# Down products of six FFN thirds as seven block products, with their weight sums made in two projections

## The edit

In the six thirds of `DOWN_WINO`, six of a third's chunks are taken as three pairs, and the down product of two blocks of rows, a pair of chunks and two slabs is made of seven block products. The seventh chunk (and the eighth of third 0) stays a plain product, added in the same banks. VectorE makes differences of `act` (into parts of K and V that are free then), ScalarE copies three partial results out of PSUM at half scale, GpSimd adds these to `h`, and VectorE adds the banks to `h` as before. The sums of weights (`ds`) are units of their own, four for each third. The first time, VectorE makes them in the projections of passes 0 and 2 from a copy of the raw unit that is loaded for this alone (`mkd`): eight pairs of units, two behind each of the first four `qk` units. Bank roles of all such groups come from one table (`BANK_ROLES`). Cut to its core:

```diff
+DOWN_WINO = ((2, 0, 1), (2, 0, 2), (3, 0, 1), (3, 0, 2), (NPASS - 1, 1, 0), (NPASS - 1, 1, 1))
+DOWN_MADE = {0: (0, (1, 2)), 2: (1, (0, 1))}
+PAIRED = 3
...
+    if (n, w, T) in DOWN_WINO:
+        own = {P2: (0, 0), P5: (1, 1), P4: (1, 0), P3: (0, 1)}
+        return [(2 * g + own[p][0], own[p][1]) for g, p in group_order(4) if p in own]
...
+def bank_roles():
+
+    roles, own, j, before = {}, 1, [0, 0], None
+    for third in WINO_THIRDS:
+        if before not in DOWN_WINO:
+            j = [0, 0]
+            own = 1 if third[2] == 0 else 1 - own
+        groups = [("gu", third, g) for g in range(nch_of(third[2]))]
+        if third in DOWN_WINO:
+            groups += [("dn", third, g) for g in range(4)]
+        for x in groups:
+            base, k = 3 * own, j[own]
+            roles[x] = base + (k + 1) % 3, base + (k + 2) % 3, base + k % 3
+            j[own] += 1
+            own = 1 - own
+        before = third
+    return roles
 
...
+def down_made(n, u):
+
+    return DOWN_MADE[n][0], DOWN_MADE[n][1][u // 4], u % 4
...
-        stream.extend((n, "dn", w, T, mp) for mp in range(4))
+        for mp in range(4):
+            stream.append((n, "dn", w, T, mp))
+            if (n, w, T) in DOWN_WINO:
+                stream.append((n, "ds", w, T, mp))
 
     def project(n, job):
-        stream.extend((n, "qk", i) for i in range(7))
+        for i in range(7):
+            stream.append((n, "qk", i))
+            for u in range(2 * i, 2 * i + 2):
+                if n in DOWN_MADE and u < 8:
+                    w, T, mp = down_made(n, u)
+                    stream.extend(((n, "mkd", w, T, mp), (n, "ds", w, T, mp)))
         stream.extend((n, "v", i) for i in range(3))
...
+    if name[1] == "mkd":
+        return PLACE[(name[0], "ds") + name[2:]]
...
+        if kind in ("dn", "ds") and (n, args[0], args[1]) in DOWN_WINO:
+            return s_dn, hd_at(n, args[0], args[1], 2 * args[2], 1)
...
-        if not made(V):
+        if not made(V) and STREAM[V][1] != "mkd":
...
+            for g, p in group_order(4) if (n, w, T) in DOWN_WINO else ():
+                i = (nch_of(T) + g) % 2
+                if p == P1:
+                    ahead(n, "dn", w, T, g)
+                if p == P2:
+                    pool.wait_ge(s_e1, e_at(n, w, T, g))
+                    pool.wait_ge(s_hd, hd_at(n, w, T, 2 * g, 0))
+                    pool.tensor_tensor(out=h[n % 2][:, 2 * g, slab(0)], in0=h[n % 2][:, 2 * g, slab(0)],
+                                       in1=c1_all[i], op=ALU.add).then_inc(s_hp, 1)
+                if p == P5:
+                    pool.wait_ge(s_e3, e_at(n, w, T, g))
+                    pool.wait_ge(s_hd, hd_at(n, w, T, 2 * g + 1, 1))
+                    pool.tensor_tensor(out=h[n % 2][:, 2 * g + 1, slab(1)],
+                                       in0=h[n % 2][:, 2 * g + 1, slab(1)],
+                                       in1=c3[i], op=ALU.add).then_inc(s_hp, 1)
+                if p == P4:
+                    pool.wait_ge(s_e2, e_at(n, w, T, g))
+                    pool.wait_ge(s_hd, hd_at(n, w, T, 2 * g + 1, 0))
+                    pool.tensor_tensor(out=h[n % 2][:, 2 * g + 1, slab(0)],
+                                       in0=h[n % 2][:, 2 * g + 1, slab(0)],
+                                       in1=c2[i], op=ALU.add).then_inc(s_hp, 1)
+            for mp in range(4 if (n, w, T) not in DOWN_WINO else 0):
...
+        def down_wino(n, w, T):
+
+            nch, c0 = nch_of(T), THIRDS[T][0]
+            single, t = range(2 * PAIRED, nch), td_before(n, w, T)
+            for g, p in group_order(4):
+                r = unit(n, "dn", w, T, g)[:, 0:2 * nch * 128].rearrange("p (a c n) -> p a c n", a=2, c=nch)
+                if p in (P6, P7, P5, P3):
+                    own = unit(n, "ds", w, T, g)[:, 0:512 * PAIRED].rearrange(
+                        "p (a q n) -> p a q n", a=4, q=PAIRED)
+                kb, ka, kd = BANK_ROLES["dn", (n, w, T), g]
+                if p == P1:
+                    take(kb, s_hd, hd_at(n, w, T, 2 * g, 1))
+                    for q in range(PAIRED):
+                        if g == 0:
+                            pe.wait_ge(s_act, group_at(n, w, c0 + 2 * q, 0))
+                        mm = pe.matmul(ps[kb], lhsT=r[:, 0, 2 * q, :], rhs=act_b[:, 4 * q, :],
+                                       start=(q == 0), stop=False, skip_group_check=True)
+                    mm.then_inc(s_dq, 1)
+                if p == P2:
+                    take(ka, s_hd, hd_at(n, w, T, 2 * g, 0))
+                    for q in range(PAIRED):
+                        if g == 0:
+                            pe.wait_ge(s_act, group_at(n, w, c0 + 2 * q + 1, 0))
+                        pe.matmul(ps[ka], lhsT=r[:, 0, 2 * q + 1, :], rhs=act_b[:, 4 * q + 2, :],
+                                  start=(q == 0), stop=False, skip_group_check=True)
+                    for c in single:
+                        if g == 0:
+                            pe.wait_ge(s_act, group_at(n, w, c0 + c, 0))
+                        mm = pe.matmul(ps[ka], lhsT=r[:, 0, c, :], rhs=act_b[:, 2 * c, :], start=False,
+                                       stop=(c == nch - 1), skip_group_check=True)
+                    mm.then_inc(s_dn, 1)
+                if p == P6:
+                    pe.wait_ge(s_e1, e_at(n, w, T, g))
+                    if g == 0:
+                        pe.wait_ge(s_td, t + 4 * PAIRED)
+                    for q in range(PAIRED):
+                        mm = pe.matmul(ps[kb], lhsT=own[:, 0, q, :], rhs=down_T(PAIRED + q), start=False,
+                                       stop=False, skip_group_check=True)
+                    mm.then_inc(s_dq, 1)
+                if p == P7:
+                    take(kd, s_hd, hd_at(n, w, T, 2 * g + 1, 0))
+                    for q in range(PAIRED):
+                        pe.matmul(ps[kd], lhsT=own[:, 1, q, :], rhs=down_T(2 * PAIRED + q), start=(q == 0),
+                                  stop=False, skip_group_check=True)
+                    for c in single:
+                        if g == 0:
+                            pe.wait_ge(s_act, group_at(n, w, c0 + c, 1))
+                        mm = pe.matmul(ps[kd], lhsT=r[:, 1, c, :], rhs=act_b[:, 2 * c + 1, :], start=False,
+                                       stop=False, skip_group_check=True)
+                    mm.then_inc(s_dq, 1)
+                if p == P5:
+                    pe.wait_ge(s_e2, e_at(n, w, T, g))
+                    for q in range(PAIRED):
+                        mm = pe.matmul(ps[kb], lhsT=own[:, 2, q, :], rhs=down_T(q), start=False,
+                                       stop=False, skip_group_check=True)
+                    mm.then_inc(s_dn, 1)
+                if p == P4:
+                    pe.wait_ge(s_e3, e_at(n, w, T, g))
+                    for q in range(PAIRED):
+                        pe.matmul(ps[kd], lhsT=r[:, 1, 2 * q + 1, :], rhs=down_T(3 * PAIRED + q),
+                                  start=False, stop=False, skip_group_check=True)
+                    if g == 0:
+                        pe.wait_ge(s_td, t + 4 * PAIRED + len(single))
+                    for c in single:
+                        mm = pe.matmul(ps[kd], lhsT=r[:, 1, c, :], rhs=down_T(4 * PAIRED + c - single[0]),
+                                       start=False, stop=(c == nch - 1), skip_group_check=True)
+                    mm.then_inc(s_dn, 1)
+                if p == P3:
+                    pe.wait_ge(s_hd, hd_at(n, w, T, 2 * g + 1, 1))
+                    for q in range(PAIRED):
+                        pe.matmul(ps[kb], lhsT=own[:, 3, q, :], rhs=act_b[:, 4 * q + 3, :], start=False,
+                                  stop=False, skip_group_check=True)
+                    for c in single:
+                        mm = pe.matmul(ps[kb], lhsT=r[:, 0, c, :], rhs=act_b[:, 2 * c + 1, :], start=False,
+                                       stop=(c == nch - 1), skip_group_check=True)
+                    mm.then_inc(s_dn, 1)
...
+                if (n, gi // 2, 2) in DOWN_WINO:
+                    act.wait_ge(s_hp, hp_until(n, gi // 2, 2))
...
+            own = WINO_THIRDS.index((n, w, T))
+            if own > 0 and WINO_THIRDS[own - 1] in DOWN_WINO:
+                act.wait_ge(s_hp, hp_until(*WINO_THIRDS[own - 1]))
...
+        def down_wino(n, w, T):
+
+            nch, acts = nch_of(T), ffn_at(n, w) * 44 + THIRDS[T][0] * 2
+            for g, p in group_order(4):
+                i, e = (nch + g) % 2, e_at(n, w, T, g)
+                kb, ka, kd = BANK_ROLES["dn", (n, w, T), g]
+                if p == P1:
+                    if g < 2:
+                        act.wait_ge(s_act, acts + 2 * (nch - 2 + g) + 1)
+                    else:
+                        act.wait_ge(s_hp, hp_at(n, w, T, g - 2, P2))
+                    act.wait_ge(s_dq, dq_at(n, w, T, g, P1))
+                    act.activation(out=c1[i], in_=ps[kb], func=AF.Copy, scale=0.5).then_inc(s_e1, 1)
```

(124 more changed lines are left out.)

## The program it belongs to

```python
h = h + 0.5 * swiglu_ffn(rms_norm(h, ffn1_norm), ffn1_w_gu, ffn1_w_down)
u = rms_norm(h, mix_norm)
qa, ka, va, qb, kb, vb = split(u @ w_in)
ya = chunk_band_attention(rms(qa), rms(ka), va, 8, a_bias, None)
yb = chunk_band_attention(rms(qb), rms(kb), vb, 2, b_alibi, b_sinks)
ga, gb = split(sigmoid(u @ w_gate))
h = h + (ga * (ya @ w_proj_a) + gb * (yb @ w_proj_b)) @ w_out
h = h + 0.5 * swiglu_ffn(rms_norm(h, ffn2_norm), ffn2_w_gu, ffn2_w_down)
h = h + sigmoid(rms_norm(h, ple_norm) @ w_ple_gate) * (p @ w_ple_proj)
# swiglu_ffn(x) = (silu(x @ w_g) * (x @ w_u)) @ w_down
```

## The kernel as it stood

| | |
|---|---|
| three runs before | 2850.11, 3170.65 and 3319.12 us |
| profiled execution: its time | 2851.18 us |
| its span (slowest core; all: 2842.9 to 2850.1) | 2850.1 us |
| TensorE busy | 2814.3 us (99%), 14332 matmuls |
| VectorE busy | 1572.0 us (55%) |
| ScalarE busy | 1329.6 us (47%) |
| GpSimd busy | 550.5 us (19%) |
| chain that ended last, by engine | TensorE 88%, ScalarE 6%, issue 3% |
| granted TensorE clock, lowest core | 0.997 |
| bytes of DMA, one core | 366.57 MB |

### Its profile

How to read it: one execution, slowest core, us unless ns; L and a number is a source line. 1 busy time by engine, 2 the same in 40 slices (tenths; PEclk the granted TensorE clock), 3 DMA queues, 4 the chain that set the end, 5 groups by cost and what they waited for, 6 DMA issues and landing times.

```text
span 2850.1 us, 49572 instructions; the slowest of 8 cores (2842.9 to 2850.1 us)
## 1 busy us (share of the span) xinstructions
PE 2814.3 (99%) x14332; PEld 1268.4 (45%) x14332; DVE 1572.0 (55%) x2561; ACT 1329.6 (47%) x2129; POOL 550.5 (19%) x507
## 2 busy tenths in 40 slices
PE   7999999999999999999999999999999999999999
PEld 3444454444444444444445444444444444444444
DVE  3346646653566656665663545566565355547455
ACT  2122366643766553443346665254335667434234
POOL 0022100332032331420020032151011123231003
PEclk9999999999999999999999999999999999999999
DMA  9973733364285666344442112534443211225443
GB/s 206 245 163 104 182 94 110 118 146 130 60 208 143 168 163 190 132 144 133 149 133 82 60 60 67 193 118 135 147 141 103 75 60 60 68 81 178 137 141 115
DMA packets 101485, 366.57 MB, mean 129 GB/s; under 512 B 11760, under 2 KB 11760, under 8 KB 100976
## 3 DMA queue, kind: packets, MB, share of 16 engines
q1 hardware_dynamic: 79360, 284.22, 30.0%
q0 software_dynamic: 21872, 79.18, 14.3%
HBM read 325.61 MB, written 91.75 MB: 146 GB/s over the span
## 4 chain that ended last, share of the span: by engine, by line
PE 88%; ACT 6%; issue 3%; DVE 1%; DMA 1%; POOL 1%; ACTq 0%; SPq 0%; DVEq 0%; POOLq 0%
PE ps L886 23%; PE ps L916 19%; PE ps L1091 7%; PE ps L1114 4%; PE ps L1099 3%; PE ps L1133 3%; PE ps L970 3%; PE ps L977 2%; PE ps L982 2%; PE ps L958 2%; PE ps L951 2%; PE ps L965 2%; PE ps L1033 2%; PE ps L944 2%; PE ps L904 2%
## 5 line engine op out<-in xcount | busy, mean ns | idle before, releaser
L886 PE MATMUL ps<-sb_xn,sb_ring 128*128 128x512 bf16 x3008 | 680.1, 381 | 5.9 <-DMA sb_ring<-w 5.5
L916 PE MATMUL ps<-sb_act,sb_ring 128*128 128x512 bf16 x2532 | 564.7, 379 | 0.0
L886 PEld LDWEIGHTS ps<-sb_xn,sb_ring 128*128 128x128 bf16 x3008 | 283.2, 98 | 360.0 <-issue 40.1
L1601 DVE SCALAR_TENSOR_TENSOR sb_h<-ps,sb_h 128x512 f32<-128x512 f32 x384 | 261.2, 689 | 262.3 <-PE ps L916 261.5
L916 PEld LDWEIGHTS ps<-sb_act,sb_ring 128*128 128x128 bf16 x2532 | 242.0, 98 | 295.2 <-issue 11.2
L709 POOL TENSOR_TENSOR sb_rstd<-sb_rstd,sb_P 128x512 f32<-128x512 f32 x144 | 189.6, 1327 | 623.7 <-ACT sb_P L1188 621.4
L1379 ACT ACTIVATE sb_P<-ps 128x1024 bf16<-128x1024 f32 (+1 forms) x208 | 207.2, 996 | 215.4 <-PE ps L1033 211.9
L1091 PE MATMUL ps<-sb_xn,sb_ring 128*128 128x512 bf16 x1024 | 231.5, 379 | 0.9 <-ACT sb_th L1429 0.9
L1007 PE MATMUL ps<-sb_xn,sb_ring 128*128 128x512 bf16 x832 | 195.9, 379 | 0.0
L1443 DVE SCALAR_TENSOR_TENSOR sb_xn<-sb_h,sb_gains,sb_rstd 128x512 bf16<-128x512 f32 x228 | 171.0, 776 | 28.5 <-ACT sb_rstd L1209 28.5
L1682 DVE SCALAR_TENSOR_TENSOR sb_tt<-sb_th,ps 128x512 f32<-128x512 f32 x128 | 87.5, 687 | 157.5 <-PE ps L1099 140.5
(11 more groups left out here) (122 smaller groups left out, 3932.6 us busy)
## 6 DMA issues: line engine op xcount, KB each, us to landing
sb_ring<-wb SPq DMA_DIRECT2D x379, 512.0 KB, 3.8
wb<-sb_ring SPq DMA_DIRECT2D x143, 512.0 KB, 5.1
sb_ring<-w POOLq DMA_DIRECT2D x99, 512.0 KB, 7.8
out<-sb_h POOLq DMA_DIRECT2D x24, 512.0 KB, 3.8
sb_h<-x SPq DMA_DIRECT2D x16, 512.0 KB, 11.1
sb_h<-x POOLq DMA_DIRECT2D x16, 512.0 KB, 6.7
out<-sb_h POOLq DMA_DIRECT2D x16, 256.0 KB, 2.7
sb_ring<-p POOLq DMA_DIRECT2D x4, 512.0 KB, 5.2
```

What stands on the lines that cost most here:

```text
L886: mm = pe.matmul(b, lhsT=r[:, e, k, :], rhs=xn[n % 2][:, k, slab(s)], start=(k == 0), stop=(k == 7))
L916: mm = pe.matmul(b, lhsT=r[:, m % 2, c, :], rhs=act_b[:, 2 * c + s, :], start=(c == 0), stop=(c == nch - 1), skip_group_check=(d < ahead))
L1601: dve.scalar_tensor_tensor(out=h[n % 2][:, m, slab(s)], in0=ps[banks[d % len(banks)]], scalar=0.25 if plain else 0.5, in1=h[n % 2][:, m, s ...
```

## On the chip

The edit cost 3.2% of the run time.

| | before | after |
|---|---|---|
| undisturbed runs | 2850.11 and 2850.93 us | 2940.77, 2941.31 and 2941.99 us |
| ratio to before, 95% interval | | 1.032, 1.0306 to 1.0334: slower |
| span of the profiled execution | 2850.1 us | 2939.6 us |
| TensorE busy | 2814.3 us (99%) | 2793.6 us (95%) |
| VectorE busy | 1572.0 us | 1621.2 us |

A forecast was written before the change was run, and what follows sets the result against it. The prediction took TensorE to bound the kernel and summed 2851 us, less 16 us for matmuls saved, plus 69 us of stalls, to 2904 us. It predicted 2905 us, range 2870 to 2940.

The forecast's parts named there:

- Which resource bounds: In the thirds that change and in the projections: TensorE bounds the kernel, busy for 99% of the span.
- sums cost by waits and not by VectorE's time: In the projections of passes 0 and 2: making the weight sums costs mainly TensorE waits for qk units, 69 us.
- Six stalls: Third to fifth qk units wait for slots of sums: step, sums, 5.0 us write-back, load of 6.1 or 4.1 us; 69 us.
- Three times each: In the projections of passes 0 and 2: TensorE stands still three times each, for 12.5 us and 10.5 us.
- Restarting TensorE may cost a little more: After the gaps in the two projections: restarting might add a little time; no us were put into the sum.
- 72 matmuls are worth 16 us, all on the path: In the six thirds: 12 matmuls fewer in each, at 0.223 us apiece, shorten the kernel by 16 us.
- I count nothing for the added work: In the six thirds: added copies, transforms and GpSimd adds fit beside TensorE and cost nothing.

## Looking back

### Why the prediction was wrong

The main cause of the outcome (2941 us against 2851, 3.2% slower) is the making of weight sums inside two projections, through the six-slot ring and the queues that feed the projection itself. With the making alone the kernel took 2945 to 2951 us; with the down products alone, 2845 us; with the making in buffers of its own and later in the stream, at the same work and bytes, 2861 us.

The forecast was 2905 us, range 2870 to 2940, so the time lies just above the range. It is slower by over 2%, which had a chance of 0.46, against 0.53 for within 2%. Point by point:

- **Which resource bounds, and that sums cost by waits and not by VectorE's time: right.** TensorE stood still for 82.7 us on weight units. When the sums got buffers of their own and a place two qk units later in the stream, with the same VectorE work, 82 of the 100 us that the two projections had lost went.
- **Six stalls, three in each projection, 12.5 us each in pass 0 and 10.5 in pass 2, 69 us: right in sum.** The six took 13.3, 12.6 and 15.2 us, and 8.4, 8.3 and 9.7 us: 67.4 us. That the sum fits is in part luck: write-backs on that chain took about 3 us, not 5.0, and the cast loads 6.8 to 9.4 us, not 6.1, so pass 0 lost 41.1 us in place of 37.5 and pass 2 26.3 in place of 31.5.
- **"Three times each": wrong, there were eight stalls.** The forecast followed the slots of the third to fifth qk units and left off there. In pass 0 the last v unit takes the slot of the last sums: a write-back of 10.5 us and a load of 10.8 us, of which TensorE waited 11.0 us. In pass 2 the sixth qk unit has a free slot, but its load is issued behind a write-back that waits for the sums, and TensorE waited 4.3 us; the order of SyncE's queue was not in the forecast. Together 15 us.
- **"Restarting TensorE may cost a little more", counted as nothing: wrong.** After most stalls eight matmuls took 3.2 to 3.6 us in place of 1.89. The granted clock was 0.64, 0.50 and 0.54 behind three of them, at or near the lower of its two levels (1.2 GHz of 2.4), against 1.00 further on. What the projections lost beyond the waits is 100 - 82.7 = 17 us over eight stalls, about 2 us each. Of this, 14.7 us are the same matmuls taking longer, and about 1 us of these fell in a dip to 0.86 with no stall ahead. The Trainium skill, page "TensorE: Matmul & The Clock Gate", section "What's actually happening", has the array at half clock after idling and at full clock after activity; behind these stalls the trace agrees.
- **"72 matmuls are worth 16 us, all on the path; I count nothing for the added work": wrong, the step that failed most in kind.** Matmuls start 0.216 us apart, so 15.5 us were there to gain; 0.223 us was busy time over a count that lacks some records (a step of eight matmuls can show seven). The Trainium skill, page "TensorE: Matmul & The Clock Gate", section "Wait — 56ns, not 53.3ns?", gives 215.7 ns for 512 columns at full clock, and the trace agrees. The down products alone gave back only 5.7 us (ratio 0.998, 0.9969 to 0.9991). In a seven-chunk third, TensorE's time went from 66.72 to 66.07 us: its down part from 24.18 to 22.23 us, 0.6 us short of the 2.6 us of 12 matmuls, while its gate part grew from 42.54 to 43.84 us. VectorE makes the last pair's differences (four, some 1.5 us) ahead of the last group's second add, on which TensorE waits 1.2 us. With the differences behind that group's adds and first gate product the wait fell from 6.6 to 0.7 us over all thirds, and the third took 64.48 us, 2.2 us less than before the change.

The sum as measured on core 4: 67 + 15 + 17 us of stalls and restarts, less 8, gives 91 us. The two forgotten stalls and the restarts, 32 us, account for most of the gap between 2905 and 2941, and the missing half of the gain, 8 us, for the rest; the six stalls came 2 us shorter than counted. On this core 3 of the 8 us gained are the slow restart that the kernel before has at the start of its last FFN; on core 0 the gain was 5 us.

Two causes stand one behind the other. In pass 0, giving the sums slots of their own, with the order of the stream as it was, took the projection from +58 to +9 us (core 0): there the slot is the cause. In pass 2 the same step left 34 of 37 us: qk loads go on the queue of the write-backs, and stand there behind one that waits for VectorE. Only with the pairs also two qk units later did pass 2 fall to +1 to +3 us. Whether the order alone, with the sums still in the ring, would do there was not tried. What remains in pass 0 at that point, 14 to 15 us (core 0: 14, against 9 before the pairs were moved), is read from the trace as VectorE waiting for raw copies (one took 11 us beside a cast load) while it holds the banks; no run takes it apart.

### What to carry to other kernels

When a prefetch ring also takes units that an engine makes, follow every later unit to the one whose slot it inherits, through the last consumer of the stage: its load starts only after compute, write-back and queue. Ask the same of the issue queue, since a load with a free slot still stands behind a write-back that waits. And place the vector work that a saving in matmuls needs behind the results that TensorE waits for next: here that brought the gain of a third from 0.65 to 2.2 us, of 2.6.

### What the runs showed of the hardware

A load of 512 KB on SyncE's queue took 3.7 us to arrive in pass 2 of the kernel after, once the write-back ahead of it had ended. It took 5.2 us right behind two other transfers (sums in buffers of their own, order unchanged), and 11 us in pass 0 beside a cast load and three write-backs (sums in buffers of their own and later in the stream). Eight stalls of 4 to 15 us were paid for again at the restart, with about 2 us each. Shorter waits can do the same or not: in the kernel before, a wait of 1.8 us and one of 1.5 us at the start of the last FFN were followed on core 4 by a clock of 0.51 (four matmuls in 1.9 us in place of 1.0), while on core 0 the same two waits were followed by the full clock.
